# Key and query projections from data without the row scale, with the scale applied behind PSUM

### Which function is being tuned?

```python
def _rmsnorm(x, g):
    y = x * lax.rsqrt(jnp.mean(x * x, axis=-1, keepdims=True) + EPS)
    return y * g

# end of layer 0
gate = sigmoid(_rmsnorm(h, g_ple) @ w_ple_gate)
h = h + (p @ w_ple_in) * gate
# shared keys and values (all positions that the window needs)
s = _rmsnorm(h, g_kv)
k = _rmsnorm((s @ w_k).reshape(n, l, 4, 64), k_norm)
v = s @ w_v
# layer 1
q = _rmsnorm((_rmsnorm(h, g_mix) @ w_q).reshape(..., 64), q_norm)
# scores q k / 8 + bias, softmax with sinks over a window of 128, times v, @ w_o, then the FFN
```

### Which lines change?

In the gate steps of layer 0, VectorE makes `XK` and `XQ` from the updated residual and the gain alone. The key projection reads `XK`; the last norm sum stands between its two halves, and the four `dense` matmuls are gone. A new `raw_head` multiplies each projection in PSUM with `RSTD` into `KN` or `QN`; the head norm then works on that. `XN` with the row scale is still made, now behind the keys' scaling, for the values alone.

```diff
+        XQ = nc.alloc_sbuf_tensor_at("XQ", [P, KC, NT1], F32, offset=ffn_at)
+        XK = nc.alloc_sbuf_tensor_at("XK", [P, KC, NT0], F32, offset=ffn_at + 4 * KC * NT1)
 ...
-            dense(1, ("wk",), 3)
-            norm_sums(2, 3, 1, NT0)
-            dense(3, ("wk",), 3)
 ...
             for c in range(2):
                 for k in range(KC):
                     if c == 0:
-                        pe.wait_ge(sem("xn_ready"), k + 1)
-                    last = mm(BK[:, 0, ...], w[:, k, P * c:P * c + P], XN[:, k, :],
+                        pe.wait_ge(sem("xk_ready"), k + 1)
+                    last = mm(BK[:, 0, ...], w[:, k, P * c:P * c + P], XK[:, k, :],
+                if c == 0:
+                    norm_sums(2, 3, 1, NT0)
 ...
             # values
+                    if c == 0:
+                        pe.wait_ge(sem("xn_ready"), k + 1)
 ...
-                    if k == 3 and c == 0:
+                    if k == 5 and c == 0:
                         head_sums(2)
 ...
             # ScalarE, head(h)
-                act.wait_ge(sem("kvq_made"), (1, 3, 5)[h])
-                A(HS[:, 0:n], BK[:, (0, 2, 3)[h], 0:n], ACT.Square)
+                act.wait_ge(sem("head_scaled"), h + 1)
+                raw = KN[...] if h == 0 else QN[:, 4 * h - 4:4 * h, :]
+                A(HS[:, 0:n], raw, ACT.Square)
 ...
             # VectorE, ple(l), behind the add of step i
+                    if l == 0:
+                        dve.wait_ge(sem("h_done"), 8 + i + 1)
+                        for k in (2 * i, 2 * i + 1):
+                            TS(XK[:, k, :], hcols(0)[:, k, :], VEC[gain of keys], None, M_)
+                            TS(XQ[:, k, :], hcols(1)[:, k, :], VEC[gain of queries], None, M_)
 ...
             rstd(2, 0)
+            def raw_head(h):
+                nt, c = (NT0, 2) if h == 0 else (NT1, 4)
+                dst = KN[:] if h == 0 else QN[:, 4 * h - 4:4 * h, :]
+                dve.wait_ge(sem("kvq_made"), (1, 3, 5)[h])
+                T(dst, BK[:, (0, 2, 3)[h], 0:c * nt], RSTD[:, NT0 - nt:NT0] broadcast, M_)
+            raw_head(0)
             for k in range(KC):
                 STT(XN[:, k, :], hcols(0)[:, k, :], VEC[gain of keys], RSTD[:, 0:NT0], M_, M_)
-            for k in range(KC):
-                STT(XQ[:, k, :], HX[...], VEC[gain of queries], RSTD[:, LO1:NT0], M_, M_)
+            raw_head(1)
 ...
             # VectorE, head(h)
-                STT(dst, BK[:, (0, 2, 3)[h], 0:n], VEC[:, g:g + 1], HR[:, 0:n], M_, M_)
+                STT(dst, dst, VEC[:, g:g + 1], HR[:, 0:n], M_, M_)
 ...
             head(0)
             head(1)
+            raw_head(2)
```

More of the change, by code:

```diff
@@ L197, in build @@
         SM = lay("SM", [P, 3, 6, 2])
-        XQ = nc.alloc_sbuf_tensor_at("XQ", [P, KC, NT1], F32, offset=tmp_at)
         HS = nc.alloc_sbuf_tensor_at("HS", [P, 2 * NT0], F32, offset=sg_at)
@@ L862, in _ @@
                     if c == 0:
-                        pe.wait_ge(sem("xn_ready"), k + 1)
-                    last = mm(BK[:, 0, NT0 * c:NT0 * c + NT0], w[:, k, P * c:P * c + P], XN[:, k, :],
+                        pe.wait_ge(sem("xk_ready"), k + 1)
+                    last = mm(BK[:, 0, NT0 * c:NT0 * c + NT0], w[:, k, P * c:P * c + P], XK[:, k, :],
                               start=c == 0 and k == 0, stop=k == KC - 1, skip_group_check=True)
+                if c == 0:
+                    norm_sums(2, 3, 1, NT0)
             last.then_inc(sem("kvq_made"), 1)
@@ L1188, in head @@
                 n = 2 * NT0 if h == 0 else 4 * NT1
-                act.wait_ge(sem("kvq_made"), (1, 3, 5)[h])
-                A(HS[:, 0:n], BK[:, (0, 2, 3)[h], 0:n], ACT.Square).then_inc(sem("head_sq"), 1)
+                act.wait_ge(sem("head_scaled"), h + 1)
+                raw = KN[:].rearrange("p c n -> p (c n)") if h == 0 else QN[:, 4 * h - 4:4 * h, :].rearrange("p c n -> p (c n)")
+                A(HS[:, 0:n], raw, ACT.Square).then_inc(sem("head_sq"), 1)
                 act.wait_ge(sem("head_summed"), h + 1)
@@ L1601, in ple @@
                     T(h, h, TMP[:, i % 2, :, 0:nt], A_).then_inc(sem("h_done"), 1)
+                    if l == 0:
+                        dve.wait_ge(sem("h_done"), 8 + i + 1)
+                        for k in (2 * i, 2 * i + 1):
+                            TS(XK[:, k, :], hcols(0)[:, k, :], VEC[:, V_GKV + k:V_GKV + k + 1], None, M_).then_inc(sem("xk_ready"), 1)
+                            TS(XQ[:, k, :], hcols(1)[:, k, :], VEC[:, V_GMIX + KC + k:V_GMIX + KC + k + 1], None,
+                               M_).then_inc(sem("xq_ready"), 1)
             dve.wait_ge(sem("cp_in"), 32)
@@ L1610, in _ @@
             rstd(2, 0)
+            def raw_head(h):
+                nt, c = (NT0, 2) if h == 0 else (NT1, 4)
+                dst = KN[:] if h == 0 else QN[:, 4 * h - 4:4 * h, :]
+                dve.wait_ge(sem("kvq_made"), (1, 3, 5)[h])
+                T(dst, BK[:, (0, 2, 3)[h], 0:c * nt].rearrange("p (c n) -> p c n", c=c),
+                  RSTD[:, NT0 - nt:NT0].unsqueeze(1).to_broadcast([P, c, nt]), M_).then_inc(sem("head_scaled"), 1)
+            raw_head(0)
             for k in range(KC):
                 STT(XN[:, k, :], hcols(0)[:, k, :], VEC[:, V_GKV + k:V_GKV + k + 1], RSTD[:, 0:NT0], M_, M_).then_inc(sem("xn_ready"), 1)
-            for k in range(KC):
-                STT(XQ[:, k, :], HX[:, k, X0COL + LO1:X0COL + NT0], VEC[:, V_GMIX + KC + k:V_GMIX + KC + k + 1], RSTD[:, LO1:NT0],
-                    M_, M_).then_inc(sem("xq_ready"), 1)
+            raw_head(1)
             def head(h):
@@ L1621, in head @@
                 link(nc.vector.reciprocal(HR[:, 0:n], HR[:, 0:n]))
-                STT(dst, BK[:, (0, 2, 3)[h], 0:n], VEC[:, g:g + 1], HR[:, 0:n], M_, M_).then_inc(sem("head_done"), 1)
+                STT(dst, dst, VEC[:, g:g + 1], HR[:, 0:n], M_, M_).then_inc(sem("head_done"), 1)
             def maxima(n):
```

### Where does the old version spend its time?

The page is one execution under the profiler, slowest core; times in us unless marked ns, Lnnn a source line. Parts: engine busy times, 40 slices in busy tenths (PEclk is TensorE's granted clock), DMA queues, the critical chain, the costliest instruction groups (busy, mean ns, idle before and its releaser), DMA issues. The chain is left out here.

```text
span 588.2 us, 13491 instructions; the slowest of 8 cores (576.8 to 588.2 us)
## 1 busy us (share of the span) xinstructions
PE 543.0 (92%) x5814; PEld 478.5 (81%) x5814; DVE 249.2 (42%) x732; ACT 159.2 (27%) x417; POOL 101.1 (17%) x218
## 2 busy tenths in 40 slices
PE   0298989999999999999999999999989989999996
PEld 0145767799999999999999999999766875766796
DVE  6999799801024332223331223132465133234332
ACT  0915635510033111111110112222126341112242
POOL 1699993000000110011110100000000000000000
PEclk9998999998898888989889898888999988889899
DMA  7932000079999996646465464555283298999501
GB/s 180 313 138 27 4 2 3 3 188 334 338 260 342 331 337 226 209 143 207 152 174 184 148 208 146 154 177 172 82 281 102 84 318 279 324 334 342 192 3 28
DMA packets 20504, 109.85 MB, mean 187 GB/s; under 512 B 4700, under 2 KB 7465, under 8 KB 8154
## 3 DMA queue, kind: packets, MB, share of 16 engines
q1 hardware_dynamic: 18204, 107.80, 58.1%
q10 hardware_dynamic: 2240, 1.18, 1.2%
HBM read 107.63 MB, written 1.60 MB: 186 GB/s over the span
## 5 line engine op out<-in xcount | busy, mean ns | idle before, releaser
L714 PE MATMUL BK<-Z,W 128*128 128x200 f32 x1088 | 211.0, 361 | 0.6 <-ACT Z L988 0.6
L714 PEld LDWEIGHTS BK<-Z,W 128*128 128x128 f32 x1088 | 208.0, 210 | 1.1 <-issue 0.9
L1149 ACT ACTIVATE CB<-EB,CP 128x202 f32<-128x202 f32 (+1 forms) x88 | 39.3, 494 | 225.0 <-DVE EB L1566 225.0
L1565 DVE TENSOR_TENSOR EB<-BK,RSTD 128x392 f32<-128x392 f32 (+1 forms) x44 | 19.0, 431 | 156.5 <-PE BK L714 156.2
L714 PE MATMUL BK<-AB,W 128*128 128x200 f32 (+1 forms) x544 | 73.3, 308 | 0.6 <-DVE AB L1583 0.6
L714 PEld LDWEIGHTS BK<-AB,W 128*128 128x128 f32 (+1 forms) x544 | 71.6, 181 | 0.8 <-issue 0.8
L1264 DVE SCALAR_TENSOR_TENSOR CB<-EB,CP,CB 128x202 f32<-128x202 f32 (+1 forms) x176 | 58.2, 376 | 26.5 <-ACT CB L1149 25.2
L714 PEld LDWEIGHTS BK<-XG,W 128*64 128x64 f32 x1664 | 58.2, 149 | 10.9 <-issue 10.7
L516 POOL TENSOR_SCALAR TAILS<-EB 128x8 f32<-128x8 f32 x44 | 8.9, 203 | 326.5 <-DVE EB L1566 326.5
L714 PE MATMUL BK<-XG,W 128*64 128x70 f32 x1664 | 60.3, 239 | 2.6 <-issue 2.6
L549 PE MATMUL BK<-UZ 128*128 128x512 f32 x24 | 13.5, 731 | 26.4 <-DMA UZ<-uz 26.4
(11 more groups left out here) (258 smaller groups left out, 599.7 us busy)
## 6 DMA issues: line engine op xcount, KB each, us to landing
W<-wall SPq DMA_DIRECT2D x94, 1024.0 KB, 9.0
XS<-xs SPq DMA_DIRECT2D x2, 1040.0 KB
UZ<-uz SPq DMA_DIRECT2D x1, 2080.0 KB, 21.9
HX<-hx SPq DMA_DIRECT2D x1, 832.0 KB, 24.6
BIAS<-bias_rows SPq DMA_DIRECT2D x4, 194.0 KB
BC<-bmat SPq DMA_DIRECT2D x1, 512.0 KB, 5.5
CC<-cmat SPq DMA_DIRECT2D x1, 512.0 KB, 22.4
PT<-pt SPq DMA_DIRECT2D x1, 400.0 KB, 13.9
```

The source lines that it names most:

```text
L714: last = mm(BK[c:c + n, bank, at0:at0 + nt], w[:, c:c + n], x, start=start, stop=stop, skip_group_check=True)
L1149: A(CB[:, s_, u, v, 0:np_ + 6], EB[:, s_, u, v, 2:np_ + 8], ACT.Identity, bias=CP[:, l, 0, ch:ch + 1], scale=CP[:, l, 3, ch:ch + 1]).then_ ...
L1565: T(EB[:, s_, u, :, 2:2 + np_], bank[:, :, 0:np_], scales(0, np_), M_)
```

### How fast was the old version?

| | |
|---|---|
| time, median of 3 (lowest to highest) | 590.96 us (590.42 to 592.95) |
| profiled execution: time, span of the slowest core | 590.02 us, 588.2 us |
| TensorE matmul busy | 543.0 us (92%) |
| VectorE busy | 249.2 us (42%) |
| ScalarE busy | 159.2 us (27%) |
| spans of the eight cores | 576.8 to 588.2 us |

### Faster or slower?

Faster: a run takes 0.64% less time than it did.

| | before | after |
|---|---|---|
| time, median of 20 runs | 591.75 us | 588.55 us |
| ratio (95% interval) | | 0.9936 (0.9916 to 0.9955) |
| profiled execution: time, span of the slowest core | 590.02 us, 588.2 us | 588.57 us, 586.8 us |
| TensorE matmul busy | 543.0 us | 543.4 us |
| VectorE, ScalarE busy | 249.2, 159.2 us | 251.0, 160.3 us |

By the ratio the kernel became faster by 0.64%, 3.8 us of 591.75 (2.7 to 5.0 us by the interval); the two medians differ by 3.2 us. The prediction of 587.6 us, 3.4 us under the 590.96 us that it started from, named that way and that size.

What follows compares the result with a forecast made beforehand. It took never-resting TensorE, partly on filler, as the bound, the attention being one chain. From 590.96 us, -3.5 + 0.4 gave about -3.1 us; 0.3 us more allowed made 587.6 us, range 585.6 to 590.2 us.

Steps and rivals of the forecast that it cites:

- The keys start 4.3 us earlier: Layer 0's last gate into the attention: the keys' projection starts at about 411.4 us instead of 415.67, 4.3 us earlier.
- The last norm sum, now between the halves, keeps about 0.8 us: Keys' projection: the last norm sum stays on TensorE, about 0.8 us, so 3.5 of the 4.3 us are won.
- The unscaled copies fit into VectorE's idle time in the gate steps: Gate steps: VectorE idles 4.15 us each; only the last two pairs, some 1.1 us, follow the last add, ready before TensorE.
- The row scale comes 2.4 us later, and the projection covers it: Keys' projection: the row scale comes about 2.4 us later, but the projection's 5.65 us cover most of it.
- The third scaling costs 0.3 to 0.6 us: Between the last queries and their reciprocal: the third scaling behind PSUM delays the second scores by 0.3 to 0.6 us.
- The stop of 1.65 us in the queries may stay: Queries' projection: TensorE's stop of 1.65 us may stay; if it vanishes, the gain is up to 4.5 us.
- Nothing behind it hides the gain: Behind the projections: the attention is one chain, so the gain of about 3.1 us is not hidden.
- The other side: the keys at a lower granted clock, to about 592.8 us: Keys' projection: without filler it runs at a lower clock, 5.65 us become about 11; time near 592.8 us.
- The sum of these terms, 3.1 us: Whole change: 3.5 us won on TensorE less 0.4 us lost, about 3.1 us faster.
- The 0.3 us added to it: Whole kernel: an allowance of 0.3 us more gain on top of about 3.1 us, giving 587.6 us.

### Why was the prediction right?

The main cause of the measured gain is the early start of the keys' projection. Four kernels run on one chip separate it from the length of TensorE's program, by the mean end of undisturbed cores (those at a granted clock of 0.97 or more). With the filler (the four matmuls whose result nobody reads) and the norm sum put back ahead of the projection and all else left as changed, the projection started 7.35 us after the bias products (6.1 us on the two cores whose filler ran at the full clock) and the end was 550.1 us. With the early start kept and the program made as long by tiny matmuls far ahead, it was 546.6 us; with the early start and the short program (the changed kernel but for the place of one block sum) 546.2 us. With the filler alone taken out of the kernel before, so a short program and a late start, it was 549.6 us, and the kernel before itself had 549.0 us. So the early start is worth 2.4 to 3.5 us at the longer program and 3.4 us at the shorter one, each with a standard error of 1 us or more. On another chip the two kernels themselves ended at 543.4 us (changed) and 549.6 us (before). Of 20 runs each, the ratio is 0.9936 (0.9916 to 0.9955).

Two pairs of traces compare the two kernels stage by stage: the first was taken with the first timed runs, at a mean granted clock of about 0.92, the second of both kernels run again on one chip, mostly at 0.98 to 0.99. Times are counted from the start of the bias products. Point by point:

- **The keys start 4.3 us earlier.** They did: 1.9 us after the bias products instead of 6.7 us as the mean of eight cores in the first pair, 6.19 on the core that was read. The mean is larger since on two cores of the kernel before the filler itself ran at the lower clock; there the keys started after 8.0 us.
- **The last norm sum, now between the halves, keeps about 0.8 us.** From the keys to the queries it is 6.29 us instead of 5.56 us: 0.73 us.
- **The unscaled copies fit into VectorE's idle time in the gate steps.** They did, but that idle time was 1.3 to 4.2 us in the four steps, not 4.15 us in each.
- **The row scale comes 2.4 us later, and the projection covers it.** It came 1.9 us later, and the first scaling behind PSUM waited 0.91 us for TensorE's projection, not for the scale.
- **The third scaling costs 0.3 to 0.6 us.** The size was right, the step was not. From the first to the second scores it took 5.15 us instead of 4.60, but with the third head norm's block sum moved back from the sixth to the fourth step of the values' projection, and all three scalings kept, it took 4.60 us again on seven of eight cores (4.92 on the other). ScalarE's square was ready at 432.1 us on the core that was read, and TensorE came to the sum at 433.32 us. The prediction charged the new product where a two-step shift in TensorE's order was the price.
- **The stop of 1.65 us in the queries may stay.** It stayed, as 0.5 to 1.7 us on the cores of the first pair, eight matmul records later in the stage.
- **Nothing behind it hides the gain.** Within the attention this held: the output projection started 3.2 us earlier in the first pair, 2.9 us in the second. Behind it the prediction left a term out. The program became four matmuls shorter, and the stop that TensorE makes in the output projection moved; that stage took 11.16 instead of 9.26 us. The FFN, in which the next such stop comes, gave back 0.3 us in the first pair and 2.4 us in the second. With five tiny matmuls in place of one filler far ahead, the output projection took 9.5 us, and the FFN 89.9 us, where the same program length as the change's had 87.9 us on that chip.
- **The other side: the keys at a lower granted clock, to about 592.8 us.** The changed kernel's trace has 1.00 from 410 to 418 us on the core that was read. A lower clock at the keys does occur. With only the filler taken away and the wait kept, the clock read 0.50 and keys to queries took 7.8 us; the idle wait of 2.5 us is not its only cause, since on three of eight cores the clock had fallen before it. Where the start was early it showed on three of eight cores in two of the four traces, for 1.6 us and not for 5.

The sum of these terms, 3.1 us, is what reached the end of the attention (3.2 and 2.9 us). The 0.3 us added to it had no row behind it, and with the stop of 1.65 us gone it would have been 4.75 us and not 4.5. That the time itself came within half a microsecond of the forecast gain is in part luck, since two later stages, neither in the sum, lost 1.1 to 1.9 us and gave back 0.3 to 2.4 us.

What remains open: the first pair of traces shows only 1.3 us up to the FFN's start and 1.6 us to the end of TensorE's work, the 20 runs 3.8 us. The profiled execution of the kernel before, 590.02 us, lay 1.7 us under its median of 591.75 us, while that of the changed kernel lay at its median, 588.57 us; the other stages scatter by about a microsecond between executions. The second pair shows 4.2 us. The lead at the attention is shown in all; how the rest splits between the moved stops and scatter is not settled.

What the stops are can be read from the traces. Over eight traces of eight cores, all 178 stops of TensorE of more than 0.3 us that are marked "issue" stand at eight places of its program, the same in every kernel: behind 3250, 3756 and 4011 matmul records most often. When work ahead is taken out, a stop therefore falls later in its stage by just as many records. The page of the profile lists a queue that carries instructions:

```profile
q8 instruction: 46, 0.75, 0.5%
```

These are 46 packets of 16 KB, and each of the 178 stops ends 0.9 to 1.6 us after the end of one of them (median 1.4 us). At the stop of 2.30 us in the changed kernel's output projection the packet ran from 467.76 to 468.69 us, and TensorE went on at 470.10 us. The reading that fits all of them is that TensorE waits there for its instructions. The Trainium skill, in "Runtime: NRT & Kernel Launch", section "Instruction fetch mechanics", says that an engine's instructions are fetched in blocks of 256, that the sequencer runs its own DMA queue for this, and that the cost of a block's boundary is mostly hidden. The traces agree with the queue and with fixed places. They do not agree with hidden, in this stretch: the stops are 0.35 to 3.7 us long. Why a packet comes late is not shown. All stops of 2 us or more lie where the DMA share is 0.9 or more, but shorter ones, up to 1.97 us, also lie at lower shares.

### What carries over to other kernels?

A scale that is the same for a whole column of a product can be applied behind PSUM, and then the reduction, root and reciprocal that make it need no longer stand ahead of TensorE; the gain is the wait, less what has to be made up behind it, and it is read from the first instruction behind the wait, not from the work removed. Filler in front of such a wait need not be the cost: here, without it, the wait remained and the keys ran at the lower clock. When a change alters the number of TensorE's instructions, look for stops marked "issue" in later stages, set them beside the packets of the instruction queue, and judge them over all stages together, since a stop avoided in one was met in the next.

### What did the runs show of the hardware?

**Stops at fixed places of TensorE's program.** In the changed kernel they come with 16 of 256 matmuls of the output projection left and again behind 189 matmuls of the FFN; in the kernel before with 24 left and behind 181. Between the two lie 255 matmul records either way (24 + 2 + 32 + 16 + 181 and 16 + 2 + 32 + 16 + 189, the 2 of a filler and the 16 of the norm sums included), each with its weight load, so 510 instructions. On 13 of the 64 cores' traces a stop shows half way too, 127 records behind the first. By the block of 256 that "Runtime: NRT & Kernel Launch", section "Instruction fetch mechanics", of the Trainium skill states, 510 instructions would be two blocks, an estimate that leaves two instructions for waits. The changed kernel, core 3, by engine around its stop of 2.30 us. Columns: length, busy us (instructions) of TensorE, its weight loads, VectorE, ScalarE and GpSimd, granted TensorE clock, DMA share, GB/s.

```profile
466.00:472.00 6.00, 3.70 (x78) 2.79 (x73) 1.44 (x6) 2.11 (x8) 0.00 (x0) 0.81 1.02 370
```

The DMA share is 1.02 there, and the clock falls to 0.81 in the mean of that stretch.

**A low clock under filler.** In the kernel before on core 7, whose keys started 8.0 us after the bias products, TensorE is busy all the time, with the small bias products and then 512-column filler, and still runs at the lower level, 0.50 or 1.2 GHz (the columns as above):

```profile
409.00:412.00 3.00, 3.00 (x20) 2.56 (x19) 0.14 (x1) 1.28 (x3) 0.00 (x0) 0.85 0.79 295
412.00:415.00 3.00, 3.00 (x7) 2.01 (x6) 0.00 (x0) 0.19 (x1) 0.00 (x0) 0.50 0.00 0
415.00:418.00 3.00, 3.00 (x10) 1.51 (x9) 2.69 (x5) 0.47 (x3) 0.00 (x0) 0.98 0.01 3
```

The norm sum between the fillers takes 1.54 us at 0.50 and 0.84 us at 1.00.

**The level of the clock differs between executions by more than the change.** The kernel before ends at 549 us on undisturbed cores in the experiments, at a mean granted clock of 0.98 to 0.99; in the first trace its cores end at 583 us on the average, at about 0.92. Core 0 spends 199 us of the first trace at 0.81, and none of the later one.
